# The sum that ends the rope of the projection blocks between attention steps, moved from VectorE to GpSimd

### Which function is being tuned?

```python
h = _rmsnorm(x, norm_g[l])
proj = h @ w_in[l]                       # 2048 tokens x 2048 -> 6808 columns
qa, kca, vca, ksa, vsa, kwa, vwa, za, ga, qb, kb, vb, zb = split(proj)

def _rope(x):                            # pairs (x1, x2) of a head
    return concatenate([x1 * cos - x2 * sin, x2 * cos + x1 * sin], axis=-1)

qa, kca, ksa, kwa = rope, 128 wide heads; qb, kb = rope, 64 wide heads
kc, vc = _compress(kca), _compress(vca)
o_cmp, p_cmp = _compressed_attention(qa, kc, vc)
sel_idx = _select_blocks(p_cmp, S)       # the 16 best blocks of 64 keys
o_sel = _selected_attention(qa, ksa, vsa, sel_idx)
o_win = _banded_attention(qa, kwa, vwa, 512)
y_a = (g0 * o_cmp + g1 * o_sel + g2 * o_win) * silu(za)
y_b = _banded_attention(qb, kb, vb, 128, sinks) * silu(zb)
x = x + concatenate([y_a, y_b]) @ w_out[l]
return _rmsnorm(x, final_g)
```

### What was edited?

For own blocks with rope except KB_VB (K1_V1, QA1 and QB1: 48 blocks) VectorE ends with the three products, and GpSimd does the sum at the block's place in the list. A new semaphore `pool_kr` counts those sums: the transpose waits for it, and so do the next writers of TA. `b.kp` and `b.kp0` are the counts after and before a block.

```diff
+        b.pool = own and bid in ROPED and bid != KB_VB
         if bid in ROPED:
...
-            c["kd"] += 2 if bid == KB_VB else 1
+            c["kp" if b.pool else "kd"] += 2 if bid == KB_VB else 1
...
# pool_program, in the walk over ORDER.items
+        elif it[0] == "mm" and it[3] == 16 and it[1].pool:
+
+            b = it[1]
+            w = 256 if b.bid == K1_V1 else 512
+            e.wait_ge(p.dve_pm, b.rd)
+            e.wait_ge(p.pe_kt, b.j - NKR + 1)
+            e.tensor_tensor(out=p.KR[b.j % NKR][:, 0:w], in0=p.TA[:, 0:w], in1=p.TB[:, 0:w], op=ALU.add
+                            ).then_inc(p.pool_kr, 1)
...
# pe_program, turn
         e.wait_ge(p.dve_kr, b.kd)
         e.wait_ge(p.act_kr, b.ka)
+        e.wait_ge(p.pool_kr, b.kp)
...
# act_program, gated blocks, before TA is written
             e.wait_ge(p.dve_kr, b.kd0)
+            e.wait_ge(p.pool_kr, b.kp0)
...
# dve_program, rope
         e.wait_ge(p.dve_kr, n_kr)
+        e.wait_ge(p.pool_kr, b.kp0)
         ... three products, the last one signals dve_pm ...
+        if b.pool:
+
+            return
         e.wait_ge(p.dve_pm, b.rd)
```

More of the change, by code:

```diff
@@ L144, in __init__ @@
         self.blocks = []
-        self.c = dict(n=0, j=0, r=0, rd=0, ra=0, kd=0, ka=0)
+        self.c = dict(n=0, j=0, r=0, rd=0, ra=0, kd=0, ka=0, kp=0)
         self.bank_of = {}
@@ L164, in block @@
         self.bank_of[bank] = b
-        b.n, b.j, b.r, b.kd0, b.rd0 = c["n"], c["j"], c["r"], c["kd"], c["rd"]
+        b.n, b.j, b.r, b.kd0, b.rd0, b.kp0 = c["n"], c["j"], c["r"], c["kd"], c["rd"], c["kp"]
+        b.pool = own and bid in ROPED and bid != KB_VB
         c["n"] += 1
@@ L179, in block @@
             c["j"] += 1
-        b.rd, b.ra, b.kd, b.ka = c["rd"], c["ra"], c["kd"], c["ka"]
+        b.rd, b.ra, b.kd, b.ka, b.kp = c["rd"], c["ra"], c["kd"], c["ka"], c["kp"]
         early = bid in (KC_KS_KW, VC_VS_VW)
@@ L632, in alloc @@
     p.pool_m, p.pool_pos, p.pool_one, p.pool_selb = sem("pool_m"), sem("pool_pos"), sem("pool_one"), sem("pool_selb")
+    p.pool_kr = sem("pool_kr")
     return p
```

### What does the profiler show before the change?

One profiled execution on the slowest core, in us unless ns is written; L12 is line 12 of the kernel. 1 busy time (PEld: TensorE's weight loads), 2 busy tenths in 40 slices (PEclk: granted clock), 3 DMA queues, 4 the chain that ended last, 5 costly groups with the idle time before them and its releaser, 6 DMA issues.

```text
span 1412.1 us, 28828 instructions; the slowest of 8 cores (1404.8 to 1412.1 us)
## 1 busy us (share of the span) xinstructions
PE 1267.8 (90%) x8691; PEld 688.0 (49%) x8854; DVE 652.0 (46%) x1553; ACT 597.8 (42%) x1104; POOL 237.2 (17%) x562
## 2 busy tenths in 40 slices
PE   2699999889699898797979999999989999999997
PEld 1355556445355455564545544554444444444443
DVE  1435543475645545664452254665553332443433
ACT  2557421456455556574656612445552232111111
POOL 0000000242212213331121001335350010000000
PEclk9899999999899999998989999999999999999999
DMA  7838084400020003000300032203005286434332
GB/s 171 210 104 213 28 143 78 86 13 20 12 46 13 13 7 62 13 14 11 61 1 2 1 70 38 45 7 61 2 1 120 44 136 149 165 134 179 138 131 89
DMA packets 37584, 99.97 MB, mean 71 GB/s; under 512 B 12480, under 2 KB 27200, under 8 KB 27584
## 3 DMA queue, kind: packets, MB, share of 16 engines
q0 software_dynamic: 10992, 36.93, 15.2%
q1 hardware_dynamic: 26448, 61.19, 13.0%
HBM read 118.26 MB, written 16.78 MB: 96 GB/s over the span
## 4 chain that ended last, share of the span: by engine, by line
PE 78%; DVE 8%; issue 5%; DMA 4%; ACT 3%; DVEq 1%; POOL 0%; ACTq 0%; SPq 0%; POOLq 0%
PE bk L850 26%; PE pvt L1035 16%; PE sc L850 15%; PE pvt L936 5%; PE sc L910 5%; PE sc L913 3%; PE bk L860 2%; DMA KV<-x 2%; ACT px L1139 2%; DMA R<-w_big 1%; DVE U L1273 1%; PE pvt L875 1%; PE pvt L980 1%; PE pvt L832 1%; PE pvt L962 1%
## 5 line engine op out<-in xcount | busy, mean ns | idle before, releaser
L850 PE MATMUL bk<-R,HT 128*128 128x512 bf16 (+1 forms) x1892 | 482.9, 372 | 17.7 <-DMA R<-w_big 8.2
L1139 ACT ACTIVATE px<-sc 128x512 bf16<-128x512 f32 (+4 forms) x576 | 278.8, 499 | 185.3 <-PE sc L913 83.0
L850 PEld LDWEIGHTS bk<-R,HT 128*128 128x128 bf16 x1968 | 184.4, 99 | 186.6 <-issue 44.6
L850 PE MATMUL sc<-R,HT 128*128 128x512 bf16 x824 | 191.9, 385 | 2.0 <-issue 0.9
L936 PE MATMUL pvt<-KV,px 128*128 128x129 bf16 x1648 | 184.9, 224 | 6.7 <-DVE U L1258 3.8
L910 PE MATMUL sc<-QYA,KV 128*128 128x512 bf16 (+3 forms) x515 | 170.5, 332 | 18.5 <-ACT px L1139 17.3
L936 PEld LDWEIGHTS pvt<-KV,px 128*128 128x128 bf16 x1648 | 131.2, 99 | 86.9 <-issue 15.1
L806 POOL TENSOR_SCALAR_AFFINE_SELECT px<-px 128x128 bf16<-128x128 bf16 x256 | 83.1, 331 | 284.3 <-ACT px L1139 281.3
L850 PEld LDWEIGHTS sc<-R,HT 128*128 128x128 bf16 x848 | 82.1, 99 | 91.8 <-issue 6.4
L860 PE MATMUL bk<-ident_s,kr 128*128 128x128 bf16 x636 | 65.0, 221 | 37.9 <-DVE kr L1201 26.0
L1191 DVE TENSOR_TENSOR ta<-bk,rt 128x512 f32<-128x512 f32 (+2 forms) x80 | 44.5, 556 | 107.9 <-PE bk L850 106.3
(11 more groups left out here) (154 smaller groups left out, 1501.7 us busy)
## 6 DMA issues: line engine op xcount, KB each, us to landing
R<-w_big POOLq DMA_DIRECT2D x20, 1024.0 KB, 13.8
KV<-x SPq DMA_DIRECT2D x19, 1024.0 KB, 4.9
R<-x SPq DMA_DIRECT2D x8, 1024.0 KB, 4.8
out<-KV SPq DMA_DIRECT2D x8, 1024.0 KB, 3.9
out<-R SPq DMA_DIRECT2D x8, 1024.0 KB, 3.8
rt<-ropeA SPq DMA_DIRECT2D x64, 96.0 KB, 2.9
HT<-w_out POOLq DMA_DIRECT2D x6, 1024.0 KB, 12.1
QYA<-x SPq DMA_DIRECT2D x5, 1024.0 KB, 7.0
```

Source lines behind the costliest of these rows:

```text
L850: i = e.matmul(p.BK[b.bank][:, 0:b.w], lhsT=p.HT[:, kc, b.tt * 128:(b.tt + 1) * 128], rhs=w_[:, kc, :], start=(kc == 0), stop=(kc == 15))
L1139: e.activation(out=p.PX[s.f % NPX][0:rows, s.lo:s.hi], in_=p.BK[s.f % 2][0:rows, s.lo:s.hi], func=ACTF.Exp, scale=1.0 / math.sqrt(128.0)). ...
```

### How long did it take before?

| | |
|---|---|
| time, median of 3 runs | 1413.25 us (1411.91 to 1414.4) |
| the profiled execution: time, span | 1413.11 us, 1412.1 us |
| busy share of PE, DVE, ACT, POOL | 90%, 46%, 42%, 17% |
| chain that ended last | PE 78%, DVE 8%, issue 5%, DMA 4%, ACT 3%, POOL 0% |
| attention A with K1_V1 and QA1, 270 to 560 us: busy PE, DVE, ACT, POOL | 257.94, 158.28, 161.40, 75.56 us |
| attention B with QB1, 885 to 970 us: the same | 79.08, 54.51, 38.55, 38.47 us |

### What did the forecast say?

The prediction took TensorE to bound the kernel where the change acts. Plus 3 us for transposes, 1 us for masks in attention A, about zero in attention B and minus 2 us for VectorE's queue gave plus 2: 1415.5 us, between 1411 and 1422.

### What happened to the run time?

Run time stayed within half a per cent, up by 0.47%.

The changed kernel takes 1419.4 us (median of 5 runs, 1418.01 to 1420.28) against 1412.38 us for the kernel before on the same chip (5 runs). The ratio is 1.0047, 95% interval 1.0037 to 1.0058: 7 us slower.

What follows compares the result with a forecast made beforehand.

Steps and rivals of the forecast that it cites:

- TensorE bounds the kernel, and little can be gained: Where the change acts, TensorE is busy almost all of both stages and VectorE has room; little gain from moving sums.
- the 28 us forecast: VectorE's work: the change takes 48 sums of 0.69 us each for 512 columns off it, some 28 us.
- The estimate of GpSimd's sum, 1.3 to 1.4 us: GpSimd's sum of two f32 inputs was estimated at twice VectorE's time, 1.3 to 1.4 us.
- In attention B ... about zero: Attention B: a select's collision with VectorE's sum goes (1.08 us, not 0.63), a longer sum ahead of the mask replaces it: about zero.
- most transposes come 12 matmuls later than the block's end: Both stages: given as the reason why nearly all of the moved VectorE work lies off the path.
- Each of about four such waits then grows by 0.7 us: TensorE's waits at transposes following their block at once: about four grow by 0.7 us or a little more, plus 3 us.
- its sum holds back the masks behind it: GpSimd works in order, so late products delay masks; in attention A, mostly hidden by four steps, given 1 us.
- The shorter queue on VectorE: In those same places VectorE's searches and unit ends come up to 0.69 us sooner: minus 2 us.
- The way to the other side: If normalising at unit ends, rather than transposes, releases TensorE, 0.69 us sooner at several gives about 1409 us; faster: chance 0.11.
- the side given a chance of 0.43: Whole kernel: slower by over 0.2%, chance 0.43.
- within 0.2%: Whole kernel: time changes by no more than 0.2% either way, chance 0.46.

### Why the time fell in the range while the growth came at other places than forecast

**The main cause.** The sum that VectorE did in 0.69 us takes GpSimd 1.27 us and ends 0.69 us later, and in attention B the transposes that read it had only 0.31 to 1.00 us to spare. 3.1 of the 7 us arise there, at the steps from a projection matmul to the transposes of the 15 QB1 blocks (3.08 us on core 4). With GpSimd's sums in attention B alone the kernel kept the whole loss (ratio 1.0044); with them in attention A alone it had none (1.0002, with the clock's help); with all as in the change but half of the columns left unsummed in attention B, so that the sum took 0.72 us, those steps grew by 0.10 us and the kernel by a ratio of 1.0013. With no sum moved and only the change's added wait instructions the ratio was 1.0023; the sums themselves thus cost about 0.0024, 3.4 us. The other half of the 7 us is the waits and the clock (below).

**TensorE bounds the kernel, and little can be gained.** Right. VectorE's busy time fell from 652.0 to 633.5 us by the pages, not by the 28 us forecast, and nothing was bought with it: the kernel with GpSimd's sums in attention A alone ran as long as before.

**The estimate of GpSimd's sum, 1.3 to 1.4 us.** Nearly right: 1.27 us for 512 columns, 0.72 us for 256. The Trainium skill, "GPSIMD Engine Reference", section 3.1, gives a two-input add of f32 on GpSimd 1.96 times VectorE's time at 2048 columns; here the traces have 1.27 against 0.69 us, 1.84 times, at 512 columns.

**The step that failed: "In attention B ... about zero".** The prediction put what the longer sum does in attention B at nothing. It looked at the masks alone. It priced what the longer sum does to the mask behind it and not what it does to the transpose that reads the sum. The thought that hid it stands earlier: "most transposes come 12 matmuls later than the block's end". That was taken for enough room, and not measured. In attention B the transposes started only 3.5 to 4.1 us after the start of the block's last matmul, and out of these come 0.62 us until VectorE starts, 1.35 us of products, 0.17 us of hand-over and 0.25 us between a sum and its reader. The rest held a sum of 0.69 us with 0.31 to 1.00 us to spare; with one of 1.27 us the step stayed the same at 4 of 15 blocks. In attention A the same 12 matmuls are spread over more steps, and the step to the transposes was the same 0.216 us before and after at nearly all blocks of QA1.

**"Each of about four such waits then grows by 0.7 us", plus 3 us for the transposes that follow their block at once.** Too much. In attention A these waits grew by 0.2, 0.5 and 0.6 us, and the fourth, the long one, shrank by 3.3 us on most cores. It had been given 2.0 us a little earlier: a K1_V1 block's sum on GpSimd waited for products that VectorE had put off behind its searches, and held back four masks. Timeline of the changed kernel, 368 to 377 us:

```profile
372.45 0.72 POOL L781 TENSOR_TENSOR kr<-ta,tb 128x256 bf16<-128x256 f32 x1 [3.73 <-DVE tb L1209]
...
373.12 1.05 POOL L816 TENSOR_SCALAR_AFFINE_SELECT px<-px 128x128 bf16<-128x128 bf16 x4
...
373.56 0.59 PE L947 MATMUL pvt<-KV,px 128*128 128x129 bf16 x4 [1.86 <-POOL px L816]
```

TensorE waited 1.86 us for the first of these masks. So the mechanism "its sum holds back the masks behind it" is real, at 2.0 us where 1 us was forecast; but VectorE went on working meanwhile, and TensorE's next wait for VectorE was 4.7 us instead of 8.1.

**The shorter queue on VectorE, forecast at minus 2 us, "searches and unit ends come up to 0.69 us sooner".** The unit ends hardly did. Behind the products of a block VectorE often goes on with the end of a unit: a tiny product `gw` of 4 columns, both inputs in SBUF, and then the large product into U. One such place of QA1 before and after, core 4:

```profile
408.93 0.69 DVE L1201 TENSOR_TENSOR kr<-ta,tb 128x512 bf16<-128x512 f32 x1 [0.17 <-DVE tb L1196]
...
410.07 0.16 DVE L1250 TENSOR_TENSOR gw<-rd,gates 128x4 f32<-128x4 f32 x1
...
410.34 0.69 DVE L1258 TENSOR_TENSOR U<-pvt,gw 128x512 f32<-128x512 f32 x1
```

```profile
410.53 1.27 POOL L781 TENSOR_TENSOR kr<-ta,tb 128x512 bf16<-128x512 f32 x1 [2.43 <-DVE tb L1209]
...
410.77 1.05 DVE L1266 TENSOR_TENSOR gw<-rd,gates 128x4 f32<-128x4 f32 x1
...
411.92 0.69 DVE L1274 TENSOR_TENSOR U<-pvt,gw 128x512 f32<-128x512 f32 x1
```

`gw` ran until GpSimd's sum was done, 1.05 us instead of 0.16. From the end of the block's last product to the start of the product into U it took 1.59 us before and 1.61 us after: the sum had left VectorE, and nothing came sooner. Twenty of the 96 `gw` products met a sum on GpSimd (0.20 to 1.05 us each); together all 96 took 27.6 us instead of 18.5, and 18.6 us again with the sums of attention A put back on VectorE. This is most of why VectorE's busy time fell by 18.5 us and not by 28. At blocks of K1_V1, whose sum is shorter, U came 0.26 us sooner (1.06 us for 1.32) instead of 0.44. What the shorter queue gave TensorE in the whole stage is not settled: attention A up to 560 us grew by 1.1 us in the changed kernel and by 2.0 us with the added waits alone, but the latter had 2.8 us more at the lower level of the clock there.

**What was not in the sum.** The added wait instructions: they make 0.8 us of the 1.1 us in attention B with ZA1, where no sum was moved at all, and with them alone the kernel took 1416.5 us, a ratio of 1.0023 or 3.2 us, of which 1.7 us is the clock. And the clock itself: 1.7 us at the begin of the output product on 7 cores instead of 1. It came with five of the six kernels that have the added waits and stayed away in one; why is not settled.

**The way to the other side**, TensorE released sooner by the normalising at the unit ends, came at one place of attention B with QB1: that wait fell by 0.8 us. One microsecond later TensorE lost the 0.8 us again, waiting for a mask that stood behind GpSimd's sum. In the kernel with half the sum the first stayed and the loss behind it was 0.25 us.

So the 1419.4 us lay inside the range of 1411 to 1422 and on the side given a chance of 0.43, while "within 0.2%" had been thought a little likelier (0.46). The growth forecast was 2 us and the measured one 7 us, and it did not come for the reasons given: attention A, where all of the forecast 2 us were to arise, grew by 1.1 us up to 560 us and lost 0.6 us again after it, and 6 us (3.2 and 1.2 in attention B, 1.7 from the clock) came from places forecast at zero. That the range held is luck in good part: it reached from 4 us below the forecast to 6.5 us above it, and the working gave no reason for a growth of 7 us.

### What carries over to other kernels?

Before work is moved to a slower engine "off the critical path", measure its slack where it is read: the time from its end to the start of its reader, at every place and stage, less the shortest such time with a wait. If the slowdown (here 0.58 us and 0.1 us of waits and hand-over) is larger than the slack in one stage, that stage loses the difference at every block, however idle the engine it leaves was. A wait is an instruction too: leave out those that an earlier wait covers, and do not put the one that comes last at the head of the list (0.36 us to the reader as the first of three, 0.25 us as the third of four). And look at what the engine that is freed does next: if it reads two operands from SBUF while the moved work runs, the time that was freed can be lost again.

### What did the runs show of the hardware?

- Wait instructions on one engine most often start 0.106 us apart on TensorE and 0.07 us on VectorE, also when what they wait for was reached long ago. Behind a late event a further wait adds this (0.36 for 0.25 us to the transposes, and 0.69 for 0.62 us to VectorE's first product); the waits ahead of it had long been passed when GpSimd's sum ended. The Trainium skill, "Perfetto Trace Analysis", section "Identifying Dependency Chains", says that such EventSemaphore instructions can stand before an instruction that waits for several engines; the trace agrees, with four in a row ahead of the transposes.
- A bubble ahead of a short group of matmuls is told by the idle time of the weight load, as "issue", and not by the list of waits: that list gave the sum 1.1 us in attention B with QB1 (4 times), and the steps grew by 3.0 us.
- GpSimd's sum and VectorE's normalising product did not slow each other: the product with one input from PSUM took 0.42 us inside the sum (0.42 before). The mask that started during VectorE's sum, both inputs in SBUF, had taken 1.08 instead of 0.63 us before the change. And VectorE's `gw`, with both inputs in SBUF, that started during GpSimd's sum took 1.05 us instead of 0.16, to the sum's end. The Trainium skill, "SBUF — State Buffer", section "SBUF: two separate sides", says that GpSimd shares a port pair with VectorE as an exclusive lock, against operations with two SBUF inputs; all three numbers agree.
